# Where the wide experts stand in the slot order of a grouped mixture-of-experts stage

### What is the reference?

```python
def moe(h, w_router, router_bias, w_gate, w_up, w_down):
    s = sigmoid(h @ w_router)                     # (384, 16)
    ...                                           # best group of 4 experts, then the top 2 in it
    gates = sum(one_hot(idx, 16) * w[..., None])  # w: the two scores, normalised to sum 1
    a = einsum('bsd,edf->bsef', h, w_gate)        # w_gate, w_up: (16, 1024, 256) per layer
    u = einsum('bsd,edf->bsef', h, w_up)
    act = silu(a) * u * gates[..., None]
    return einsum('bsef,efd->bsd', act, w_down)   # w_down: (16, 256, 1024) per layer
# per layer:
x = x + g1 * mixer(modulate(x, ...))
x = x + g2 * moe(modulate(x, ...), ...)
```

### What does the change do?

The twelve sorted experts are laid out from the emptiest to the fullest: the eight with 64 places follow the four fixed ones, and the four with 96 places come last. The number of places, blocks, matmuls and weight units stays the same. Of the sorted experts, places 4 to 11 now lie two to a block in blocks 3 to 6, and places 12 to 15 in blocks 7 to 9. DVE's routing arithmetic has one more instruction per layer.

```diff
-SIZES = [WIDE] * (2 * FIXED) + [NARROW] * (E - 2 * FIXED)
+SIZES = [WIDE] * FIXED + [NARROW] * (E - 2 * FIXED) + [WIDE] * FIXED
 STARTS = [sum(SIZES[:i]) for i in range(E)]
...
                 link(V_.tensor_tensor(ahead, place_key[:, :].unsqueeze(1).to_broadcast([P, m, m]),
-                                      place_key[:, :].unsqueeze(2).to_broadcast([P, m, m]), ALU.is_gt))
+                                      place_key[:, :].unsqueeze(2).to_broadcast([P, m, m]), ALU.is_lt))
                 link(V_.tensor_reduce(place_of[:, :], ahead, AX.X, ALU.add))
-                V_.tensor_scalar(cap_of[:, FIXED:E], place_of[:, :], FIXED - 0.5, float(WIDE - NARROW), ALU.is_lt,
+                few = float(E - 2 * FIXED)
+                V_.tensor_scalar(cap_of[:, FIXED:E], place_of[:, :], few - 0.5, float(WIDE - NARROW), ALU.is_gt,
                                  ALU.mult)
-                link(V_.tensor_scalar(start_of[:, FIXED:E], place_of[:, :], float(FIXED), float(WIDE - NARROW),
-                                      ALU.min, ALU.mult))
+                link(V_.tensor_scalar(start_of[:, FIXED:E], place_of[:, :], few, -few, ALU.max, ALU.add))
+                link(V_.tensor_scalar(start_of[:, FIXED:E], start_of[:, FIXED:E], float(WIDE - NARROW), None, ALU.mult))
```

### What did one profiled run look like?

How to read it: one execution, slowest core, us unless ns; L and a number is a source line. 1 busy time by engine, 2 the same in 40 slices (tenths; PEclk the granted TensorE clock), 3 DMA queues, 4 the chain that set the end, 5 groups by cost and what they waited for, 6 DMA issues and landing times.

```text
span 1711.7 us, 26512 instructions
## 1 busy us (share of the span) xinstructions
PE 1460.2 (85%) x10765; PEld 878.6 (51%) x10765; DVE 542.7 (32%) x1326; ACT 374.9 (22%) x985; POOL 196.9 (12%) x287
## 2 busy tenths in 40 slices
PE   2889898698998898698889988969989899969983
PEld 1766685232576576332374455843327666763321
DVE  0125614111526524111333243232115146251104
ACT  0104512111211622111120333111112035221101
POOL 0100021010213011110110000210111000120002
PEclk9889999899998999899999999989999999989997
DMA  9797035899959224899948323468997850339993
GB/s 337 282 323 257 2 137 207 327 418 422 362 200 323 48 99 156 326 398 421 385 175 272 79 74 111 159 240 355 421 407 269 292 164 2 123 137 361 422 418 108
DMA packets 125059, 428.70 MB, mean 250 GB/s; under 512 B 13123, under 2 KB 55062, under 8 KB 100358
## 3 DMA queue, kind: packets, MB, share of 16 engines
q1 hardware_dynamic: 96854, 350.32, 53.6%
q0 software_dynamic: 21136, 72.73, 12.4%
q10 hardware_dynamic: 6944, 3.91, 0.8%
HBM read 389.22 MB, written 40.26 MB: 251 GB/s over the span
## 4 chain that ended last, share of the span: by engine, by line
PE 67%; DMA 13%; DVE 8%; issue 5%; POOL 2%; ACT 2%; ACTq 1%; SPq 0%; DVEq 0%; POOLq 0%
PE bank L1668 59%; DMA work<-in_moe_w_gate 4%; PE bank L1831 3%; DMA ring<-in_w_mod 2%; DMA h_slots<-xn,row_of 2%; DMA hT<-h_slots 2%; PE bank L1991 2%; POOL h_slots L799 1%; ACTq L591 1%; PE bank L1725 1%; ACT pp L1020 1%; POOL small L694 1%; DVE xn L1167 1%; PE bank L1876 1%; DVE gbc L1164 1%
## 5 line engine op out<-in xcount | busy, mean ns | idle before, releaser
L1668 PE MATMUL bank<-ring,pp 128*32 128x512 f32 x2312 | 324.0, 608 | 13.0 <-issue 10.9
L1668 PE MATMUL bank<-ring,hT 128*128 128x256 f32 (+3 forms) x1142 | 273.8, 400 | 5.9 <-DVE kT L1433 2.6
L1668 PEld LDWEIGHTS bank<-ring,hT 128*128 128x128 f32 x1142 | 214.7, 197 | 62.4 <-issue 29.4
L1668 PE MATMUL bank<-work,pp 128*32 128x512 f32 x888 | 238.5, 621 | 3.1 <-DVE pp L1542 2.4
L1668 PE MATMUL bank<-ring,xn 128*128 128x256 f32 x768 | 168.2, 380 | 0.0
L1668 PEld LDWEIGHTS bank<-ring,pp 128*32 128x32 f32 x2312 | 89.1, 112 | 138.3 <-issue 137.3
L1668 PEld LDWEIGHTS bank<-ring,xn 128*128 128x128 f32 x768 | 145.0, 190 | 19.4
L1668 PE MATMUL bank<-V,pp 128*32 128x512 f32 x640 | 119.4, 615 | 25.5 <-issue 21.5
L1558 DVE TENSOR_TENSOR pp<-bank,pp 128x256 f32<-128x256 f32 x40 | 17.0, 425 | 341.5 <-ACT pp L1097 341.5
L1668 PE MATMUL bank<-ring,condT 128*32 128x256 f32 x1536 | 97.6, 400 | 16.9 <-DMA ring<-in_w_mod 16.9
L1020 ACT ACTIVATE pp<-bank,neg_max 128x384 f32<-128x384 f32 x192 | 95.8, 515 | 13.8 <-DVE neg_max L1449 10.1
(11 more groups left out here) (249 smaller groups left out, 1553.3 us busy)
## 6 DMA issues: line engine op xcount, KB each, us to landing
ring<-in_w_mod SPq DMA_DIRECT2D x96, 1024.0 KB, 9.0
ring<-in_moe_w_down SPq DMA_DIRECT2D x52, 1024.0 KB, 16.9
ring<-in_moe_w_gate SPq DMA_DIRECT2D x32, 1024.0 KB, 11.7
ring<-in_moe_w_up SPq DMA_DIRECT2D x32, 1024.0 KB, 12.2
hT<-h_slots POOLq DMA_DIRECT2D x36, 512.0 KB, 11.7
V<-in_moe_w_gate SPq DMA_DIRECT2D x16, 1024.0 KB, 13.5
V<-in_moe_w_up SPq DMA_DIRECT2D x16, 1024.0 KB, 16.9
work<-in_moe_w_gate SPq DMA_DIRECT2D x16, 1024.0 KB, 9.7
```

The costliest lines, as they stand in the source:

```text
L1668: return pe.matmul(out, lhsT, rhs, start=start, stop=stop)
```

### How fast was the old version?

| | before |
|---|---|
| median of three runs | 1713.58 us |
| profiled execution, its own time | 1713.52 us |
| its span in the profile | 1711.7 us |
| PE busy | 1460.2 us (85%) |
| weight loads of PE | 878.6 us (51%) |
| DVE / ACT / POOL busy | 542.7 / 374.9 / 196.9 us |
| moved by DMA | 428.70 MB, mean 250 GB/s |
| the chain that ended last | PE 67%, DMA 13%, DVE 8%, issue 5% |

### What did the forecast say?

The prediction took the expert stage to be bound by PE and full DMA, lying close together. From 1713.6 us it added 4 for moved waits and 1 for DVE, less 2 for the freed place: about 1716 us, range 1697 to 1733.

### Did it help?

Slower: a run takes 1.4% more time than it did.

The changed kernel took 1737.87 us (median of three runs, 1737.41 to 1743.63) against 1713.58 us: a ratio of 1.014, 95% interval 1.009 to 1.019. It is slower by some 24 us.

What follows compares the result with a forecast made beforehand.

Steps and rivals of the forecast that it cites:

- PE takes 12.0 us a block, DMA 17.5 us for a block with two new experts: Expert stage: fed PE starts a block every 12.0 us; six units plus rows on full DMA take 17.5 us.
- The waiting is moved from blocks 8 and 9 to 6 and 7, not removed: Expert stage: some 9 us of waiting per layer shifts to earlier blocks, about +1 us per layer, +4 in all.
- Block 7's experts arrive at about 401 us: Expert stage, counted from 337 us: PE wanted them at 396; blocks 8 and 9 then run at PE's pace.
- The strongest way to slower: Block 9's gate and up queue behind two more down units, each layer ending 5 us later: 1735 us; over 1% slower 0.18.
- One more DVE instruction: Routing path: the added vector instruction costs under 1 us in all.
- A down unit's place free a block earlier: End of the expert stage: one place released sooner for the next layer's weights, worth perhaps 1 to 2 us.

### Why was the prediction wrong?

**The main cause.** Up to the last block that waits, the expert stage is bound by the transfer of expert weights, at 420 to 424 GB/s from block 4 on, in both kernels. The change makes the last block that waits long for a transfer block 7 instead of block 9. Counted from the first fill behind block 2, block 7 needs 22 weight units (1 MB each) and started 69.0 us later; before, block 9 needed 28 and started 87.6 us later (3.14 and 3.13 us a unit). So the last wait ends 18.6 us sooner, but PE then has two more blocks to do behind it, at 12 us each and the first slowed by a lower clock (+2.9 us in layer 0): block 9 starts 8.3 us later in that layer. DMA runs dry meanwhile: 282 GB/s in the last block's interval of layer 0, against 414 before, when it kept loading until the last block. From the end of block 1's gate and up to the end of block 9's (their marks) the layers took 115.4, 113.1, 115.3 and 112.7 us against 108.8, 108.7, 108.6 and 107.1, 23.3 us more in sum, while the profiled spans differ by 24.3. With half the expert bytes in three of the layers, both orders took 97.0 to 97.2 us in those layers. With the wide experts in the middle, so that DMA stays full to the end again and block 9 once more starts 87.6 us behind that fill, the stages took 107.0 to 108.2 us and the kernel 1712.46 us, the old time (ratio 1.0006, interval 0.998 to 1.003); its first stage began 3.8 us sooner and between the stages it took 7.1 us more, so within a few us that equality is chance.

**Point by point.**

- *PE takes 12.0 us a block, DMA 17.5 us for a block with two new experts.* Right: blocks 5, 6 and 7 of layer 0, which each waited for such a transfer, started at 368.20, 385.71 and 403.16 us, 17.5 us apart.
- *The waiting is moved from blocks 8 and 9 to 6 and 7, not removed.* It moved to 5, 6 and 7. Block 5 was predicted to be met in time; PE waited 4.83 us ahead of it.
- *Block 7's experts arrive at about 401 us, block 9 starts at 425.5 against 424.54: about +1 us per layer.* This is the step that failed: its arrival times were sized too small. The 22 units were priced from bytes, 2.5 us a unit and 2.5 us a block for the rows, 64 us from 337 us on. The trace of the kernel before already had a measured time for 22 units: their fills began at 336.9 us and block 8, which needs them, started at 408.4, that is 71.5 us. After the change it was 69.0 us (334.14 to 403.16). In the time frame of before (this stage began 2.8 us earlier) block 7 started at 405.9, not 401: 4.9 us late in layer 0.
- *Where these 4.9 us were lost.* All of them ahead of block 5: in the time frame of before it started at 371.0 us, against an arrival predicted for 366. From the first fill to block 5's start DMA moved 13.60 MB at a mean of 399 GB/s, 34.1 us; the prediction had 29 us at 422 GB/s, or 12.2 MB. It took DMA as full from the first fill on, and left out part of the bytes that other transfers moved meanwhile.
- *The clock behind a wait was left out for block 7.* In layers 0 and 2 PE waits 3.88 and 3.69 us just ahead of block 7, and the block's gate and up take 9.87 and 10.02 us; in layers 1 and 3 it waits 2.11 and 2.33 us and they take 7.08 and 7.07. The granted clock of the interval is 0.82 in layer 0. Block 7 starts at the same point in all four layers (80.8 to 81.1 us behind block 1's mark), so the clock explains why layers 1 and 3 lost less. While a later block waits for DMA anyhow, such a loss is hidden (block 6's gate and up took 9.91 us in layer 1 and 8.47 in layer 2, and block 7 started no later for it); at the last block that waits it is not. It adds 2.9 us in layer 0. 4.9 + 2.9 = 7.8 us brings the predicted +1 for the start of block 9 to about +9; measured was +8.3 (430.02, or 432.8 in the time frame of before, against 424.54). At block 9's mark it is +6.6: before, block 9's own gate and up ran slowly behind a wait (9.2 us to the mark), and afterwards they did not (7.5).
- *The strongest way to slower: gate and up 15 queue behind two more down units; 1735 us.* The number was close to the 1737.87 measured, the mechanism was not. Blocks 8 and 9 ran at PE's pace (12.0 and 12.2 us), and with these down units put back behind gate and up 15 the kernel took 1749.68 us, slower still.
- *One more DVE instruction, under 1 us in all.* It takes 0.17 us of busy time in each layer; the forecast holds.
- *A down unit's place free a block earlier is worth 1 to 2 us for the next layer.* The next layer's first fill was issued at 429.8 instead of 433.4 us, but from block 9 to block 1 of the next layer the time went by -0.2, +2.6 and +1.7 us. No gain shows; the two positive ones are not traced.

The rows of the new instruction and its neighbours (DVE, layer 0, kernel after) show its price:

```profile
277.44 0.17 DVE L1276 TENSOR_SCALAR start_of<-place_of 128x12 f32<-128x12 f32 x1
277.64 0.17 DVE L1277 TENSOR_SCALAR start_of<-start_of 128x12 f32<-128x12 f32 x1
```

PE's rows at the start of block 7, in layer 0 and then in layer 1 (kernel after), show the clock:

```profile
403.16 1.08 PE L1669 MATMUL bank<-V,pp 128*32 128x512 f32 x3 [3.88 <-issue]
403.99 1.10 PE L1669 MATMUL bank<-V,pp 128*32 128x512 f32 x3
...
409.41 0.61 PE L1669 MATMUL bank<-V,pp 128*32 128x512 f32 x3
```

```profile
806.01 0.63 PE L1669 MATMUL bank<-V,pp 128*32 128x512 f32 x3 [2.11 <-issue]
806.44 0.63 PE L1669 MATMUL bank<-V,pp 128*32 128x512 f32 x3
```

Groups of the same shape last 1.08 and 1.10 us behind the longer wait and 0.61 later on, and 0.63 from the start behind the shorter one: the lower and the upper of TensorE's two clocks, 1.2 and 2.4 GHz. The Trainium skill, "TensorE: Matmul & The Clock Gate", Part 1, describes just this: the throttled clock is the default, and activity releases it. The trace agrees for the longer wait.

**Why a unit costs more than its own bytes.** The DMA view of the kernel after, from the first of those fills to block 7's start: GB/s in 40 slices of 1.7 us, then by queue (packets, MB, share of 16 engines):

```profile
GB/s 128 365 413 432 422 332 408 429 448 401 434 427 413 424 413 436 417 424 427 398 439 429 415 420 432 427 394 436 417 422 417 429 422 410 436 408 427 417 427 427
DMA packets 4520, 28.40 MB, mean 411 GB/s; under 512 B 528, under 2 KB 528, under 8 KB 1582
q1 hardware_dynamic: 3293, 24.03, 84.2%
q0 software_dynamic: 1222, 4.30, 15.4%
```

24.03 MB are weights (the 22 units are 23.1 MB, the rest belongs to units ahead of them and behind them), and 4.30 MB are rows that POOL's queue gathers and stores. The sum runs at 411 GB/s, with the first two slices at 128 and 365, so the rows and the slow start are paid for by the weights: 69.0 / 22 = 3.14 us a unit, all included, against 64 / 22 = 2.9 in the prediction. The Trainium skill, "DMA: Bandwidth & Descriptors", section "Issuing engines are not separate DMA queues", says that DMAs of all issuing engines run on the same 16 DMA engines and interleave. The trace agrees: the two queues' shares add up to 99.6%.

### What carries over to other kernels?

Where a stage has work in two currencies (bytes per block, matmuls per block) and little buffer between them, ask what the transfers still do when the last wait ends: PE work behind the last block that waits for a transfer is added to DMA's time, while waits ahead of it were free in this kernel as long as DMA stayed full. So here the transfer-heavy blocks belonged at the end or spread out, and the light ones not all behind them; in another kernel that is the first thing to try. And before pricing transfers from bytes and a bandwidth, look for a mark in the trace that already times the same set of transfers.

### What did the runs show that I had not expected?

- An early wait (4.7 to 5.0 us idle, and a slower clock behind it) cost the stage nothing: with the wide experts in the middle block 5 came 18.7 to 20.3 us behind block 4 in every layer, and the stage still took 107.0 to 108.2 us, against 107.1 to 108.8 before.
- Halving the expert bytes in three layers was worth 43 us (1711.64 to 1668.75), of which the profiled intervals from block 1 to 9 account for about 33; layer 0, with full fills, stayed at 108.9 us.
- Moving two fills of down units behind gate and up 15 cost 12 us over the changed kernel. Down units that come late stop PE ahead of block 7's down matmuls, and with them block 9's gate and up behind these (1.46 to 1.48 us in layers 0 to 2), and the clock fell at block 7 in all four layers in place of two. Together the stages account for 6.6 us; the rest of the 12 us is open.
